# Part one's decay by a product scan, weights in halves, folds in quarters, and post-norm and cross-attention scales applied later

### Which function is being tuned?

```python
def rms_norm(x, w):
    y = xf * lax.rsqrt(jnp.mean(xf * xf, axis=-1, keepdims=True) + EPS)
    return (y * w.astype(jnp.float32)).astype(x.dtype)
...
    f = lb + (1.0 - lb) * jax.nn.sigmoid(fr)        # forget gates
    k = (1.0 - lb) * jax.nn.sigmoid(-fr)
    log_f = jnp.log(f)
...
        bc = jnp.cumsum(gc, axis=2)                 # recurrence, chunkwise
        S = S * jnp.exp(b_last[:, :, 0, :])[..., None] + jnp.einsum(
            'bhsk,bhsv->bhkv', kc * jnp.exp(b_last - bc), vc)
...
        m = jnp.concatenate([attn, rec], axis=-1) @ w_out[l]
        x = x + rms_norm(m, mix_post_norm[l])
        h = rms_norm(x, ca_pre_norm[l])
        mem_n = rms_norm(mem, mem_norm[l])
        c = memory_cross_attention(h, mem_n, ca_wq[l], ca_wk[l], ca_wv[l], ca_wo[l])
        x = x + rms_norm(c, ca_post_norm[l])
        h = rms_norm(x, ffn_pre_norm[l])
        y = conv_ffn(h, ffn_w_up[l], ffn_conv_w[l], ffn_conv_b[l], ffn_w_down[l])
        x = x + rms_norm(y, ffn_post_norm[l])
```

### What does the change do?

In part one a running sum of logarithms and an exponential give way to one product scan over the gates: ScalarE's steps `ln` and `pw` are gone there, and VectorE's `fg` writes straight to the scan's source. The first projection weights are loaded and scaled in halves (`stf`/`scf` for `f`, then `sti`/`sci` for `i`), and each fold matrix is loaded by four DMAs of two rows. The post-norms multiply the product by the norm's weight first (`pm`, `fm`) and by the row's reciprocal root where it is added to x (`padd`, `fadd`). The cross-attention pre-norm no longer scales the activation (`n1h` is a plain copy of x): a new small step `nm` scales the row maxima, and the exponential `ce` takes the scale. The orders of all five queues in part one and the mixer are new.

```diff
@@ orders, cut to a few lines of each engine @@
...
-n0t.0:0 n0t.1:0 f.0:0 f.1:2 i.0:0 n0t.2:2 ktt.0:6 i.1:0 sacc.0 n0t.3:2 ktt.1:6 f.2:4 f.3:0 sacc.1 i.2:2 mmt.0:0
...
+n0t.0:0 f.0:2 n0t.1:4 f.1:0 ktt.0:6 i.0:2 n0t.2:4 sacc.0 i.1:0 mmt.0:2 ktt.1:6 n0t.3:4 f.2:0 sacc.1 i.2:2 f.3:4
...
-cdve.0 cdve.1 cdve.2 cdve.3 n0h.0 sc.0 n0h.1 sc.1 sc.2 sc.3 n0h.2 sc.4 n0h.3 sc.5 sc.6 sc.7 n0h.4 n0h.5 fg.0
...
+cdve.0 cdve.1 scf.0 scf.1 scf.2 scf.3 cdve.2 scf.4 scf.5 cdve.3 scf.6 scf.7 n0h.0 n0h.1 n0h.2 sci.0 n0h.3 sci.1
...
-xl.0 xl.1 stl.0 stl.1 stl.2 stl.3 xl.2 xl.3 stl.4 stl.5 stl.6 stl.7 xl.4 xl.5 xl.6 xl.7 ml.0 ml.1 xl.8 stl.8
...
+stf.0 stf.1 stf.2 stf.3 xl.0 xl.1 xl.2 xl.3 xl.4 xl.5 sti.0 sti.1 sti.2 sti.3 xl.6 ml.0 ml.1 xl.7 xl.8 xl.9 xl.10
...
@@ -912,34 +913,19 @@
                 if s < NP:
                     dst = T0 if s % 2 else Ft
                     if s >= 2:
-                        act.wait_ge(*at("kt", s - 2))
+                        act.wait_ge(*at("fg", s - 2))
                 else:
                     dst = Ft
-                    act.wait_ge(*at("kt", s - 1))
+                    act.wait_ge(*at("fg" if s == NP else "kt", s - 1))
                 ins = A(out=dst, in_=U(("f", s)), func=AF.Tanh, scale=0.5)
             elif kind == "ln":
                 act.wait_ge(*at("fg", s))
-                if s < NP:
-                    src, dst = (T0, Lb) if s % 2 else (Ft, Lt)
-                    if s >= 2:
-                        act.wait_ge(*at("pcar", s - 1))
-                    ins = A(out=dst.rearrange("p (h t) -> p h t", h=4)[:, :, 1:257],
-                            in_=src.rearrange("p (h t) -> p h t", h=4), func=AF.Ln)
-                else:
-                    if s == NP:
-                        act.wait_ge(*at("pcar", NP - 1))
-                        act.wait_ge(*at("pw", NP - 1))
-                    else:
-                        act.wait_ge(*at("wa", s - 1))
-                        act.wait_ge(*at("qt", s - 1))
-                    ins = A(out=Lt[:, 0:1024], in_=Ft, func=AF.Ln)
-            elif kind == "pw":
-                act.wait_ge(*at("scan", s))
-                if s >= 1:
-                    act.wait_ge(*at("kt", s - 1))
-                src = Lb if s % 2 else Lt
-                ins = A(out=Et.rearrange("p (h t) -> p h t", h=4),
-                        in_=src.rearrange("p (h t) -> p h t", h=4)[:, :, 0:256], func=AF.Exp)
+                if s == NP:
+                    act.wait_ge(*at("kt", NP - 1))
+                else:
+                    act.wait_ge(*at("wa", s - 1))
+                    act.wait_ge(*at("qt", s - 1))
+                ins = A(out=Lt[:, 0:1024], in_=Ft, func=AF.Ln)
             elif kind == "en":
                 act.wait_ge(*at("sub", s))
                 if s > NP:
@@ -1020,17 +1006,15 @@
                 ins = A(out=dst, in_=U((src, s)), func=AF.Square, accum_out=pss[:, c:c + 1])
             elif kind == "n1q":
                 act.wait_ge(*at("padd0", s))
-                if s - 2 > FB:
-                    act.wait_ge(*at("pq1", s - 2))
-                if s <= FB + 2:
-                    act.wait_ge(*at("sc", 31))
-                ins = A(out=hc[s % 2], in_=X[x_mid(s)], func=AF.Square, accum_out=nss2(s))
+                act.wait_ge(*at("pq0", s))
+                ins = A(out=mix[s % 2], in_=X[x_mid(s)], func=AF.Square, accum_out=nss2(s))
             elif kind == "ce":
-                act.wait_ge(*at("mxx", s))
+                act.wait_ge(*at("nm", s))
                 b4 = 4 * (s % 2)
                 for h in range(4):
                     ins = A(out=hc[s % 2][:, h * 256:(h + 1) * 256], in_=U(("cs", s))[:, h * 256:(h + 1) * 256],
-                            func=AF.Exp, bias=nmx[:, b4 + h:b4 + h + 1], accum_out=csum[:, b4 + h:b4 + h + 1])
+                            func=AF.Exp, bias=nmx[:, b4 + h:b4 + h + 1], scale=mrb[:, s % 2:s % 2 + 1],
+                            accum_out=csum[:, b4 + h:b4 + h + 1])
             elif kind in ("fke", "fve"):
                 src = "fk" if kind == "fke" else "fv"
                 act.wait_ge(*at(src, s))
@@ -1148,24 +1140,30 @@
                     sc_ = vecs[:, V_ONW:V_ONW + 1]
                 else:
                     sc_ = 1.0
-                if i == 0:
-                    dve.wait_ge(s_c[0], 16)
                 ins = dve.tensor_scalar(dst, stg[i % 4][:, 0:n], sc_, None, ALU.mult)
             elif kind == "fg":
                 dve.wait_ge(*at("th", s))
                 if s == 0:
                     dve.wait_ge(*at("cdve", 3))
                 src = T0 if s < NP and s % 2 else Ft
+                if 2 <= s < NP:
+                    dve.wait_ge(*at("kt", s - 2))
                 for h in range(4):
-                    ins = dve.tensor_scalar(src[:, h * 256:(h + 1) * 256], src[:, h * 256:(h + 1) * 256],
+                    if s < NP:
+                        dst = (Lb if s % 2 else Lt)[:, h * 257 + 1:h * 257 + 257]
+                    else:
+                        dst = src[:, h * 256:(h + 1) * 256]
+                    ins = dve.tensor_scalar(dst, src[:, h * 256:(h + 1) * 256],
                                             lbB[:, h:h + 1], lbA[:, h:h + 1], ALU.mult, ALU.add)
             elif kind == "scan":
-                dve.wait_ge(*at("ln", s))
                 if s < NP:
+                    dve.wait_ge(*at("fg", s))
                     dve.wait_ge(*at("pcar", s))
-                    L_ = Lb if s % 2 else Lt
-                    ins = dve.tensor_tensor_scan(L_, pmask, L_, 0.0, ALU.mult, ALU.add)
-                else:
+                    if s >= 1:
+                        dve.wait_ge(*at("kt", s - 1))
+                    ins = dve.tensor_tensor_scan(Ep, Lb if s % 2 else Lt, Pc, 0.0, ALU.mult, ALU.add)
+                else:
+                    dve.wait_ge(*at("ln", s))
                     ins = dve.tensor_tensor_scan(Lt[:, 0:1024], rmask, Lt[:, 0:1024], 0.0, ALU.mult, ALU.add)
             elif kind == "sub":
                 dve.wait_ge(*at("cr", s))
@@ -1175,10 +1173,12 @@
                                         ALU.subtract)
             elif kind == "kt":
                 if s < NP:
-                    dve.wait_ge(*at("pw", s))
+                    dve.wait_ge(*at("scan", s))
                     if s >= 1:
                         dve.wait_ge(*at("ktt", s - 1))
-                    F_ = T0 if s % 2 else Ft
+                    F_ = (Lb if s % 2 else Lt).rearrange("p (h t) -> p h t", h=4)[:, :, 1:257]
+                    E_ = Ep.rearrange("p (h t) -> p h t", h=4)[:, :, 0:256]
+                    K_ = kt.rearrange("p (h t) -> p h t", h=4)
                 else:
                     dve.wait_ge(*at("en", s))
                     if s == NP:
@@ -1266,7 +1266,7 @@
             elif kind == "on":
                 dve.wait_ge(*at("rcp", s))
                 if s - 2 > FB:
-                    dve.wait_ge(*at("pq0", s - 2))
+                    dve.wait_ge(*at("n1q", s - 2))
                 elif s <= FB + 2:
                     dve.wait_ge(*at("sc", 31))
                 ov = U(("pv", s, 0)).rearrange("p (g n) -> p g n", g=2)[:, :, 0:260] \
@@ -1277,23 +1277,33 @@
                                         .to_broadcast([128, 2, 4, 64]), ALU.mult)
             elif kind in ("pm0", "pm1"):
                 i = 1 if kind == "pm1" else 0
-                dve.wait_ge(*at(f"pb{i}", s))
+                dve.wait_ge(*at(f"pq{i}", s))
                 if s == FB + 1:
                     dve.wait_ge(s_wb[i], 16)
                     dve.wait_ge(*at("sc", 31))
                 if key in tmp_before:
                     dve.wait_ge(*at(*tmp_before[key]))
+                ins = dve.tensor_tensor(tmp, U(("vw" if i else "wo", s)), wb[i], ALU.mult)
+            elif kind in ("padd0", "padd1"):
+                i = 1 if kind == "padd1" else 0
+                dve.wait_ge(*at(f"pm{i}", s))
+                dve.wait_ge(*at(f"pb{i}", s))
+                if i == 0:
+                    dve.wait_ge(*xm_has(s))
                 c = (s % 2) * 2 + i
-                ins = dve.scalar_tensor_tensor(tmp, U(("vw" if i else "wo", s)), prb[:, c:c + 1], wb[i],
-                                               ALU.mult, ALU.mult)
-            elif kind in ("padd0", "padd1"):
-                dve.wait_ge(*at("pm0" if kind == "padd0" else "pm1", s))
-                if kind == "padd0":
-                    dve.wait_ge(*xm_has(s))
-                ins = dve.tensor_tensor(X[x_mid(s)], X[x_mid(s)], tmp, ALU.add)
+                ins = dve.scalar_tensor_tensor(X[x_mid(s)], tmp, prb[:, c:c + 1], X[x_mid(s)], ALU.mult, ALU.add)
             elif kind == "n1h":
+                dve.wait_ge(*at("padd0", s))
+                if s - 2 > FB:
+                    dve.wait_ge(*at("pq1", s - 2))
+                if s <= FB + 2:
+                    dve.wait_ge(*at("sc", 31))
+                ins = dve.tensor_copy(hc[s % 2], X[x_mid(s)])
+            elif kind == "nm":
+                dve.wait_ge(*at("mxx", s))
```

(115 more changed lines are left out.)

351 lines of the change are left out of this document (147 added, 204 removed).

### What did one profiled run look like?

One profiled execution on the slowest core, in us unless ns is written; L12 is line 12 of the kernel. 1 busy time (PEld: TensorE's weight loads), 2 busy tenths in 40 slices (PEclk: granted clock), 3 DMA queues, 4 the chain that ended last, 5 costly groups with the idle time before them and its releaser, 6 DMA issues.

```text
span 2031.0 us, 37254 instructions; the slowest of 8 cores (2015.2 to 2031.0 us)
## 1 busy us (share of the span) xinstructions
PE 1871.9 (92%) x11191; PEld 1007.9 (50%) x11364; DVE 1466.8 (72%) x2265; ACT 1123.1 (55%) x1910; POOL 557.0 (27%) x1285
## 2 busy tenths in 40 slices
PE   4889899889888999899988999999999999999998
PEld 2666565555545555555544444444444444444443
DVE  4555777766766667677766878969595978869594
ACT  5886765555555556555555545546362645546361
POOL 2321233332433334332232431212222121212100
PEclk9999999999999999899998999999999999999999
DMA  9758845765666744344376931221203031211201
GB/s 260 179 126 185 239 126 113 140 138 131 141 125 141 141 110 110 96 98 94 89 185 178 195 102 63 73 73 53 94 15 108 25 104 42 78 69 53 94 1 63
DMA packets 245940, 225.96 MB, mean 111 GB/s; under 512 B 201616, under 2 KB 201872, under 8 KB 245392
## 3 DMA queue, kind: packets, MB, share of 16 engines
q1 hardware_dynamic: 237888, 197.88, 36.3%
q0 software_dynamic: 7856, 25.69, 8.1%
HBM read 166.38 MB, written 45.61 MB: 104 GB/s over the span
## 4 chain that ended last, share of the span: by engine, by line
PE 77%; issue 5%; DMA 5%; DVE 5%; ACT 4%; POOL 2%; SPq 1%; DVEq 0%; ACTq 0%; POOLq 0%
PE ps L839 29%; PE ps L850 15%; PE ps L801 12%; PE ps L694 9%; PE ps L723 7%; DMA tT_sb<-hc_sb 2%; DMA hT_sb<-h_sb 1%; DMA tT_sb<-mix_sb 1%; SPq L1552 1%; DMA X_sb<-xall 1%; ACT P_sb L1014 1%; POOL sm_sb L1389 1%; ACT L862 1%; POOL P_sb L1484 1%; DVE kt_sb L1191 0%
## 5 line engine op out<-in xcount | busy, mean ns | idle before, releaser
L839 PE MATMUL ps<-h2T_sb,upw_sb 128*128 128x512 bf16 x2755 | 606.8, 379 | 6.8 <-DVE cb_sb L1351 1.7
L839 PEld LDWEIGHTS ps<-h2T_sb,upw_sb 128*128 128x128 bf16 x2816 | 274.6, 98 | 332.7 <-issue 3.2
L850 PE MATMUL ps<-dnw_sb,aT_sb 128*128 128x512 bf16 x1381 | 303.8, 379 | 1.4
L1386 POOL TENSOR_SCALAR sm_sb<-sm_sb 128x1 f32<-128x1 f32 x230 | 74.1, 322 | 840.3 <-ACT junk_sb L1088 273.1
L1068 ACT ACTIVATE cb_sb<-ps,vecs_sb 128x512 f32<-128x512 f32 x352 | 254.6, 775 | 31.1 <-PE ps L839 29.4
L1341 DVE SCALAR_TENSOR_TENSOR cb_sb<-ps,vecs_sb,cb_sb 128x511 f32<-128x511 f32 x352 | 247.0, 742 | 20.9 <-ACT uh_sb L1075 10.0
L1351 DVE SCALAR_TENSOR_TENSOR cb_sb<-ps,vecs_sb,cb_sb 128x510 f32<-128x510 f32 x352 | 245.9, 739 | 0.0
L850 PEld LDWEIGHTS ps<-dnw_sb,aT_sb 128*128 128x128 bf16 x1408 | 137.8, 98 | 166.1
L1389 POOL TENSOR_TENSOR sm_sb<-sm_sb 128x1 f32<-128x1 f32 x230 | 152.7, 664 | 34.8 <-POOL sm_sb L1386 7.7
L1081 ACT ACTIVATE cb_sb<-cb_sb 128x512 f32<-128x512 f32 x176 | 110.8, 630 | 71.7 <-DVE cb_sb L1351 71.2
L1088 ACT ACTIVATE junk_sb<-ps 128x1024 bf16<-128x1024 f32 x32 | 32.7, 1023 | 201.4 <-PE ps L850 201.3
(11 more groups left out here) (172 smaller groups left out, 2881.1 us busy)
## 6 DMA issues: line engine op xcount, KB each, us to landing
X_sb<-xall SPq DMA_DIRECT2D x97, 512.0 KB, 4.6
x2d<-X_sb SPq DMA_DIRECT2D x33, 512.0 KB, 2.9
xn_sb<-x2d SPq DMA_DIRECT2D x33, 512.0 KB, 4.8
xr_sb<-x2d SPq DMA_DIRECT2D x32, 512.0 KB, 3.6
out<-xr_sb SPq DMA_DIRECT2D x32, 512.0 KB, 2.7
stg_sb<-wst SPq DMA_DIRECT2D x24, 512.0 KB, 8.6
upb<-wup POOLq DMA_DIRECT2D x22, 512.0 KB, 6.1
upw_sb<-upb SPq DMA_DIRECT2D x22, 512.0 KB, 4.8
```

The lines of the kernel that those rows point to most:

```text
L839: ins = mm(u[:, 512 * v:512 * v + 512], upw[:, j, v * 1024 + k * 128:v * 1024 + (k + 1) * 128], h2T[:, k, :], start=k == 0, stop=k == 7)
L850: ins = mm(u[:, n * 512:(n + 1) * 512], aT[:, j, i * 128:(i + 1) * 128], dnw[:, j, n * 512:(n + 1) * 512], start=j == 0, stop=j == NJ - 1)
```

### How long did it take before?

| | |
|---|---|
| time, median of 3 (lowest) | 2031.2 us (2029.63) |
| the profiled execution: time, span of its slowest core | 2032.51 us, 2031.0 us |
| spans of the eight cores | 2015.2 to 2031.0 us |
| TensorE busy (PE) | 1871.9 us, 92% |
| VectorE (DVE), ScalarE (ACT), GpSimd (POOL) busy | 1466.8, 1123.1, 557.0 us |
| chain that ended last | PE 77%, issue 5%, DMA 5%, DVE 5%, ACT 4%, POOL 2% |
| table loads of ScalarE, first 320 us | 24, 30.8 us in all |

### Did it help?

Run time went down by 3.4%.

The kernel after takes 1961.8 us (median; 1959.53 to 1968.42) against 2032.85 us before in the same comparison: ratio 0.9657, 95% interval 0.9643 to 0.9672, 3.4% or about 70 us faster. Two of the six runs of the kernel before were slow (2314 and 2316 us); they are in its median and not in the ratio. The profiled execution's eight cores span 1947.0 to 1958.6 us.

What follows compares the result with a forecast made beforehand. TensorE was taken to bound the kernel, so only its idle time and the clock lost after it could be won: 20 + 2 + 14 + 1 = 37 us, less 2 us for waits elsewhere, gave 1996 us, range 1968 to 2018.

Steps and rivals of the forecast that it cites:

- The mixer: Mixer: TensorE's waits on transposed cross-attention input and post-norm buffers, some 29 us scaled, halve as both chains lose GpSimd's root: 14 us.
- The clock: First 220 us: clock that TensorE loses after idle time comes back with the removed idle time, 2 us.
- Part one: First 220 us: product scan, half weights and smaller fold loads remove a third to a half of TensorE's idle time, about 20 us.
- The tail: Behind the kernel's last product: it loses about 1 us.
- The way to the other side: Mixer: new orders put copies or key steps first, 33 blocks each wait 1 us more, part one no shorter: 2060 us.

### Why was the prediction wrong?

The direction was right and the size was not: 35 us forecast, about 70 measured, and 1961.8 us is outside the range from 1968 to 2018.

**The main cause of the gain** is that the queues' orders were made anew together with steps that can bear them. On core 5 the mixer gave 51 of 64 us, and 35 of these are idle time of TensorE. Of the 35, 22 fell before one product, the windowed attention's scores, which mostly waits until other steps have read its PSUM banks (the buffers of products): 26.7 us before, 4.8 after. That goes with the orders: 22.9 and 23.3 us in the two kernels with new steps and old orders, 4.8 to 6.2 us in all five with the new orders, whatever their steps. But the new orders lose more than that if the input of the cross-attention scores comes late. After, this input is a plain copy that waits for no reciprocal root and stands 1.5 places behind the sum it reads in VectorE's order, where the scaled one stood 4.1 places behind (means over 33 blocks in the two tables of orders). TensorE's order uses that time: the cross-attention scores follow the output product after 8.9 steps on average, and 10.1 before. Neither half gains anything by itself. With every new step in the old orders the kernel took 2045.5 us against 2037.6; with the mixer's old steps, the scaling in its later place, in the new orders it took 2080.0 us. With the new kernel's copy alone moved 0 to 7 places later it took 2038.9 us, and TensorE's wait for that input rose from 17 to 69 us. The engines run their queues in fixed order, so a shorter chain is only slack until the queues are packed against it.

- *The mixer: both chains lose a root, half of some 29 us of waits goes, about 14 us.* This is the step that failed. It measured 50.7 us on core 5 (852.5 to 801.8 us), 35 us of idle time and 15 us of clock, and 47 to 63 us over the eight cores. The 14 us came from the two waits of TensorE that name the moved steps. They were the wrong thing to scale. The wait for the transposed cross-attention input hardly changed in total (17.8 to 17.2 us over the mixer on core 5), and the shorter chains left to themselves were worth less than nothing (with all new steps in the old orders the mixer took 861.7 us). The other wait, for the buffers that the post-norm frees, was 5.9 us of the 26.7 before the windowed scores; the other releasers there, the exponential of earlier scores first (9.5 us), were not counted, and their waits fell too because the orders changed.
- *The clock.* The prediction gave it 2 us, in part one alone, and nothing in the mixer. That term failed too. On core 5 TensorE's busy time for the same products fell from 1880.8 to 1858.8 us over the whole kernel, 22 of that core's 64 us, 15 of them in the mixer. Idle time removed was paid again by half: 42 us of idle time gone, 22 us of slow clock with it.
- *Part one: a third to a half of the idle time of the first 220 us, about 20 us, with 2 us of clock.* Somewhat too high: part one ended 12.5 us earlier on core 5, and 11 to 21 us earlier over the eight cores. The mechanism is there: table loads in the first 320 us fell from 24 to 9, ScalarE's busy time between 50 us and the end of part one from 143.2 to 97.6 us, and TensorE's wait for the keys that it transposes from 12.0 to 3.1 us. A new wait of 5.3 us, for ScalarE to copy the transposed keys, takes part of that back. Idle time between 50 us and part one's end fell from 20.8 to 16.1 us only, so most of the 45 us of ScalarE lay off the path. The first 50 us idle as long as before (29.4 to 28.4 us): the first x blocks are now loaded behind four weight halves, and TensorE stands 21.3 us for them in one wait, where it stood 21.5 us in two. From the first state product to the last the new steps gain 4.5 us in the old orders (180.2 to 175.7 us) and 5.5 in the new. The other 7 us lie ahead of the first state product, which starts at 45.5 instead of 52.5 us.
- *The tail loses about 1 us.* Right: from the last up product to the end 46.7 us became 45.6 us on core 5. The post-norm's product no longer waits for the root. The MLP lost nothing else.
- *The way to the other side*, new orders that make each block wait 1 us more, did not happen; but the runs show how near it lies. Moving one copy by 2.7 places on average cost 71 to 77 us, over 2 us for each of 33 blocks.

On the table loads, the Trainium skill, "ScalarE: Activation LUTs", section "What ACT_TABLE_LOAD costs", gives about 1283 ns for the load itself, and the traces agree: 1283 ns each, before and after.

Three points stay open. Whether another VectorE step moved by as little would cost as much was not tried, so the copy may be one tight step of several; the post-norms' root, put back, costs 24 to 29 us in the same orders. The scaled norm in the copy's new place was not tried either, so it is not shown that the copy has to be free of the root to stand there. By the tables of orders the two would wait for each other only in the first two of the 33 blocks, where GpSimd's root stands behind work that waits for VectorE steps later than the copy. Late in the order, the root and the scale cost 15 to 17 us more than the plain copy. And no run took part one's product scan, weight halves and folds apart.

### What carries over to other kernels?

Where every engine runs a fixed queue, removing latency from a chain can yield nothing until the orders are made again for it, and an order made for short chains can break when one step moves: here the new steps alone gave +0.5%, the new orders with the mixer's old steps +2.1%, both together -3.4%. So don't price such a change by the waits that name the changed steps. List the idle time before each product of the stretch with all its releasers, buffer readers too: that, with the slow clock that follows it, is the room that a new packing can reach. Here it was 81.5 us in the mixer, of which 35 went.

### What had not been expected

TensorE's clock returned half as much as the idle time did: 42 us of idle time and 22 us of busy time for the same products on core 5. And VectorE's largest wait of the mixer, 71 us for a root, vanished with the new steps in the old orders while the kernel became 0.5% slower. Other waits filled its place (VectorE idled 253 us of the mixer before and 255 then), so the longest wait of an engine off the path told nothing of the time.
